# A decoder block on Trainium2: the FFN input's first eight tiles transposed by transfers, output tiles in four bank pairs

## The edit

Tiles 0 to 7 of the FFN's input are no longer transposed by TensorE and copied by VectorE; SyncE issues a transposing transfer for each, as it already does for tiles 8 to 15, into the same `xn2T`. The normalisation of tile i now waits for the transfer of tile i-2, which reads the same buffer. The output projection's tiles use the four bank pairs in turn, (2, 6, 4, 0), and each waits for the tile four before it; before, tiles from 4 on used three pairs. The pieces of `w_down` issued beside the output projection go from eight to four, and the other 18 are issued in the FFN's first half. Left out of the diff are only the declarations of two semaphores that are no longer used.

```diff
--- before.py
+++ after.py
...
@@ -204,7 +204,7 @@
     s_tap1, s_tap0 = sem("s_tap1"), sem("s_tap0")
     s_lsub, s_lmul = sem("s_lsub"), sem("s_lmul")
     s_psum, s_prs, s_post, s_res = sem("s_psum"), sem("s_prs"), sem("s_post"), sem("s_res")
-    s_frs, s_fn, s_x2T, s_act = sem("s_frs"), sem("s_fn"), sem("s_x2T"), sem("s_act")
+    s_frs, s_fn, s_act = sem("s_frs"), sem("s_fn"), sem("s_act")
 
 
 
@@ -235,7 +235,7 @@
 
 
     def bank_o(i):
-        return (2, 4, 0, 6)[i] if i < 4 else 2 * (i % 3)
+        return (2, 6, 4, 0)[i % 4]
 
     def adds(m):
         return 3 * (m // 4) + m % 4
@@ -366,7 +366,7 @@
                 pool.wait_ge(s_ya, 16)
                 for j in range(NYB):
                     pool.wait_ge(d_y[j], 128)
-            while f < (i + 1) // 2:
+            while f < (i + 1) // 2 - 4:
                 pool.dma_start(out=w_down[:, f:f + 1, :], in_=w_down_v[:, f:f + 1, :]).then_inc(d_wd, 16)
                 f += 1
         for n in range(C_F + NWR, len(chunks)):
@@ -424,13 +424,16 @@
 
         for p in range(16):
             unphase(p)
+
+        def xn2_tr(i):
+            sp.wait_ge(s_fn, i + 1)
+            sp.dma_start_transpose(out=xn2T[:, :, i % 8 * 128:(i % 8 + 1) * 128], in_=xn[i % 2][:, :]).then_inc(
+                d_tr[i % 2], 16)
+
+        for i in range(8):
+            xn2_tr(i)
         sp.wait_ge(s_post, 2 * NT)
         sp.dma_start(out=gain_b[:, :], in_=gains_d[3:4, :].partition_broadcast(128)).then_inc(d_gb, 16)
-
-        def xn2_tr(i):
-            sp.wait_ge(s_fn, i + 1)
-            sp.dma_start_transpose(out=xn2T[:, :, (i - 8) * 128:(i - 7) * 128], in_=xn[i % 2][:, :]).then_inc(
-                d_tr[i % 2], 16)
 
         sp.wait_ge(s_bu, 2 * NF)
         xn2_tr(8)
@@ -627,41 +630,28 @@
                     ln_sums(m - 1)
 
 
-        def xn2_tr(i):
-            pe.wait_ge(s_fn, i + 1)
-            if i >= 2:
-                pe.wait_ge(s_x2T, i - 1)
-            else:
-                pe.wait_ge(s_post, 8)
-            transpose_tile(banks[6 + i % 2], xn[i % 2], 128, s_tr2)
-
         pe.wait_ge(d_wo, 64)
         for i in range(NT):
             if i % 4 == 0:
                 pe.wait_ge(s_ya, 12 + i // 4 + 1)
                 for lc in range(4):
                     pe.wait_ge(d_y[(i + lc) % NYB], 32 * (i // 4 + 1))
-            if i >= 7:
-                pe.wait_ge(s_post, 2 * (i - 3) + 2)
-            elif i >= 4:
+            if i >= 4:
                 pe.wait_ge(s_post, 2 * (i - 4) + 2)
             elif i == 0:
                 pe.wait_ge(s_ca, 20)
             elif i == 1:
-                pe.wait_ge(s_ya, 16)
-            elif i == 2:
-                pe.wait_ge(s_cact, 20)
-            else:
                 pe.wait_ge(s_msq, NG)
                 pe.wait_ge(s_var, NG)
+            elif i == 2:
+                pe.wait_ge(s_ya, 16)
+            else:
+                pe.wait_ge(s_cact, 20)
             for dh in range(2):
                 for k in range(KD):
                     mm = pe.matmul(banks[bank_o(i) + dh][:, :], y[:, k, i * 128:(i + 1) * 128],
                                    w_out[:, k, dh * 512:(dh + 1) * 512], start=(k == 0), stop=(k == KD - 1))
                 mm.then_inc(s_mix, 1)
-            if 6 <= i <= 13:
-                xn2_tr(i - 6)
-
 
 
         for hf in range(2):
@@ -672,13 +662,10 @@
                 for t2 in range(2):
                     n = 2 * (hf * NF + f) + t2
                     q = 2 * f + t2
-                    if hf == 0 and q < 4:
-                        pe.wait_ge(s_x2T, 8)
-                        pe.wait_ge(s_post, 2 * NT if q >= 2 else 2 * (NT - 2))
-                    elif hf == 1 and q < 4:
-                        pe.wait_ge(d_tr[0], 32 * t2 + 32)
-                        pe.wait_ge(d_tr[1], 32 * t2 + 32)
-                        pe.wait_ge(s_post, 2 * (NT + 8) if q >= 2 else 2 * (NT + 6))
+                    if q < 4:
+                        pe.wait_ge(d_tr[0], 64 * hf + 32 * t2 + 32)
+                        pe.wait_ge(d_tr[1], 64 * hf + 32 * t2 + 32)
+                        pe.wait_ge(s_post, 2 * (NT + 8 * hf) if q >= 2 else 2 * (NT + 8 * hf - 2))
                     if q >= 4:
                         pe.wait_ge(s_silu, n - 3)
                     proj(bank_a(n), wring[c % NWR], xn2T, t2 * 512, 512, s_ba)
@@ -878,10 +865,8 @@
 
         def xn2_norm(i):
             act.wait_ge(d_h[i], 16)
-            if i >= 10:
-                act.wait_ge(d_tr[i % 2], 16 * (i // 2 - 4))
-            elif i >= 2:
-                act.wait_ge(s_tr2, i - 1)
+            if i >= 2:
+                act.wait_ge(d_tr[i % 2], 16 * (i // 2))
             norm_stats(i, h[:, i, :], xn[i % 2][:, :], 128, F_SS + i, F_STD + i, s_fsq, s_fstd)
 
 
@@ -1153,20 +1138,12 @@
         def xn2_norm(i):
             norm_apply(i, h[:, i, :], xn[i % 2][:, :], 128, F_STD + i, F_RS + i, gain_a[:, :], s_fstd, s_frs, s_fn)
 
-        def xn2_copy(i):
-            j = i % 8
-            dve.wait_ge(s_tr2, i + 1)
-            tp = banks[6 + i % 2][:, :].bitcast(BF16).rearrange("p (k t) -> p k t", k=KD)
-            dve.tensor_copy(xn2T[:, :, j * 128:(j + 1) * 128], tp[:, :, :]).then_inc(s_x2T, 1)
-
         dve.wait_ge(d_gb, 16)
         dve.wait_ge(d_ga, 32)
         for i in range(NT):
             post_norm(i, bank_o(i), h[:, i, :], M_SH, M_ST, M_STD, M_RS)
             if 4 <= i < 12:
                 xn2_norm(i - 4)
-            if 6 <= i <= 13:
-                xn2_copy(i - 6)
         for hf in range(2):
             for q in range(2 * NF):
                 n = 2 * NF * hf + q
```

More of the change, by code:

```diff
@@ L190, in build_nc @@
     s_bc, s_bh, s_bb = sem("s_bc"), sem("s_bh"), sem("s_bb")
-    s_mix, s_tr2 = sem("s_mix"), sem("s_tr2")
+    s_mix = sem("s_mix")
     s_ba, s_bu, s_down = sem("s_ba"), sem("s_bu"), sem("s_down")
```

## The program it belongs to

```python
h = concat([meta, x])
xn = rms_norm(h, pre_mix_norm)
b_gate, c_gate, h_a, glu_val, glu_gate = split(xn @ w_in)          # 5 x 512
y_a = b_gate * causal_depthwise_conv(c_gate * h_a, conv_a_w)        # 3 taps
z = causal_depthwise_conv(glu_val * sigmoid(glu_gate), conv_b_w) + conv_b_bias   # 31 taps
y_b = silu(layer_norm(z, ln_b_gain, ln_b_bias))
h = h + rms_norm(concat([y_a, y_b]) @ w_out, post_mix_norm)         # output projection
xn = rms_norm(h, pre_ffn_norm)                                      # the FFN's input
ff = (silu(xn @ w_gate) * (xn @ w_up)) @ w_down                     # width 2816
out = (h + rms_norm(ff, post_ffn_norm))[16:]
```

## Where the time went without the edit

| | before |
|---|---|
| time, median of 3 runs (lowest to highest) | 722.25 us (719.83 to 722.82) |
| the profiled execution's own time | 719.65 us |
| its span on the slowest core, core 4 (all cores) | 718.1 us (712.2 to 718.1) |
| TensorE busy | 699.8 us, 97% |
| VectorE, ScalarE, GpSimd busy | 288.7, 233.0, 132.5 us |
| granted TensorE clock, per core | 0.993 to 0.999 |

### One profiled run, no edit

One profiled execution on the slowest core, in us unless ns is written; L12 is line 12 of the kernel. 1 busy time (PEld: TensorE's weight loads), 2 busy tenths in 40 slices (PEclk: granted clock), 3 DMA queues, 4 the chain that ended last, 5 costly groups with the idle time before them and its releaser, 6 DMA issues.

```text
span 718.1 us, 11489 instructions; the slowest of 8 cores (712.2 to 718.1 us)
## 1 busy us (share of the span) xinstructions
PE 699.8 (97%) x3889; PEld 329.9 (46%) x3889; DVE 288.7 (40%) x492; ACT 233.0 (32%) x520; POOL 132.5 (18%) x257
## 2 busy tenths in 40 slices
PE   6999999999999999999999999999999999999996
PEld 4554554544444444444444444444444444444442
DVE  3556734788867841211112344423111211113332
ACT  5436444564566531111111333212111111112111
POOL 3354750110022232222211100001111111000000
PEclk9999999999999999999999999999999999999999
DMA  7999773655449999777754543314545455201111
GB/s 187 212 233 207 152 163 90 104 90 108 74 78 190 189 182 163 123 108 123 116 84 70 87 86 88 89 59 88 75 73 86 66 85 74 44 1 59 60 58 58
DMA packets 51469, 76.86 MB, mean 107 GB/s; under 512 B 14147, under 2 KB 26563, under 8 KB 51412
## 3 DMA queue, kind: packets, MB, share of 16 engines
q0 software_dynamic: 23648, 48.97, 42.6%
q1 hardware_dynamic: 27764, 27.16, 14.0%
HBM read 90.92 MB, written 8.39 MB: 138 GB/s over the span
## 4 chain that ended last, share of the span: by engine, by line
PE 83%; DMA 7%; issue 3%; DVE 3%; ACT 2%; SPq 1%; DVEq 0%; ACTq 0%; POOLq 0%
PE bank L455 58%; PE bank L703 21%; DMA sb_y<-x 5%; PE bank L659 2%; DMA sb_h<-x 2%; PE bank L532 2%; SPq L405 1%; ACT sb_xn L710 1%; ACT sb_h L873 1%; PE bank L462 1%; DVE sb_h L1149 0%; DVE sb_xn2T L1160 0%; SPq L383 0%; DVE sb_xn L938 0%; DVE sb_sq L1075 0%
## 5 line engine op out<-in xcount | busy, mean ns | idle before, releaser
L455 PE MATMUL bank<-sb_xn2T,sb_wr 128*128 128x512 bf16 x1408 | 304.2, 379 | 0.0
L455 PEld LDWEIGHTS bank<-sb_xn2T,sb_wr 128*128 128x128 bf16 x1408 | 137.7, 98 | 166.1 <-issue 0.2
L1178 DVE TENSOR_TENSOR sb_actb<-bank,sb_sring 128x512 bf16<-128x512 f32 x88 | 60.9, 692 | 238.1 <-PE bank L455 236.8
L703 PE MATMUL bank<-sb_w_down,sb_actb 128*128 128x512 bf16 x704 | 152.3, 379 | 0.0
L902 ACT ACTIVATE sb_sring<-bank 128x512 f32<-128x512 f32 x88 | 52.6, 598 | 243.1 <-PE bank L455 243.1
L703 PEld LDWEIGHTS bank<-sb_w_down,sb_actb 128*128 128x128 bf16 x704 | 68.9, 98 | 83.0
L455 PE MATMUL bank<-sb_xnT,sb_wr 128*128 128x512 bf16 (+1 forms) x448 | 85.9, 349 | 0.0
L259 POOL DMA_DIRECT2D sb_wr<-w_gate x44 | 23.2, 528 | 274.5 <-PE bank L455 269.7
L455 PE MATMUL bank<-sb_xnT,sb_w_out 128*128 128x512 bf16 x256 | 58.6, 379 | 1.2 <-DVE sb_xnT L948 1.2
L455 PEld LDWEIGHTS bank<-sb_xnT,sb_wr 128*128 128x128 bf16 x448 | 38.6, 97 | 44.7 <-issue 0.8
L659 PE MATMUL bank<-sb_w_out,sb_y 128*128 128x512 bf16 x256 | 56.7, 379 | 0.1
(11 more groups left out here) (103 smaller groups left out, 468.0 us busy)
## 6 DMA issues: line engine op xcount, KB each, us to landing
sb_wr<-w_gate POOLq DMA_DIRECT2D x44, 256.0 KB, 3.9
sb_wr<-w_up POOLq DMA_DIRECT2D x44, 256.0 KB, 4.8
sb_y<-x SPq DMA_DIRECT2D x16, 512.0 KB, 10.3
sb_h<-x POOLq DMA_DIRECT2D x16, 512.0 KB, 9.7
out<-sb_h SPq DMA_DIRECT2D x15, 512.0 KB, 2.6
sb_w_down<-w_down POOLq DMA_DIRECT2D x22, 256.0 KB, 7.2
sb_g4mem<-sb_gt SPq DMA_DIRECT2D x64, 67.0 KB, 3.9
sb_g4mem<-sb_gt POOLq DMA_DIRECT2D x64, 67.0 KB, 3.5
```

Of the source, the lines that this page charges most:

```text
L455: mm = pe.matmul(bank[:, 0:ncol], w[:, k, :], src[:, k, col0:col0 + ncol], start=(k == 0), stop=(k == KD - 1))
L703: mm = pe.matmul(banks[bank_d(g) + dh][:, :], actb[:, f, j * 128:(j + 1) * 128], w_down[:, f, dh * 512:(dh + 1) * 512], start=(f == 0), st ...
L1178: dve.tensor_tensor(out=actb[:, f, t2 * 512:(t2 + 1) * 512], in0=bank_u(n)[:, :], in1=sring[n % 2][:, :], op=ALU.mult).then_inc(s_act, 1)
```

## On the chip

Run time went up by 4.0%.

The kernel after takes 749.05 us (median of 4, 743.96 to 750.98), the kernel before 721.04 us beside it. The ratio is 1.0398, 95% interval 1.0371 to 1.0426: slower by about 28 us. The profiled execution took 743.96 us; its slowest core is core 2, with a span of 742.4 us, against 718.1 us before.

The account below looks back on a forecast made before the run. The prediction took TensorE as the limit: at most 4.7 us saved before the FFN, less 0.3 us, starts the FFN 4.3 us earlier, so 722.25 becomes 718.0 us, range 715.8 to 724.5.

Parts of the forecast that it names:

- TensorE sets the time: From the first output-projection matmul (195.51 us) to the FFN's first (255.81), TensorE almost never pauses; both FFN halves follow its pace.
- at most 4.7 us can be won before the FFN: Output projection: without TensorE's eight transposes, its 256 matmuls take 55.6 us and could end near 251.1 instead of 255.81.
- four bank pairs and the later loads of w_down cost nothing: Projection and FFN: bank pairs let TensorE run further ahead; later w_down loads lie under 150 us of matmuls.
- two normalised tiles take one landing plus 3.1 us: Normalisation before the FFN: each tile needs the buffer two before; 3.1 us runs from ScalarE's square to VectorE's multiply's end.
- the 7.2 that VectorE needs: VectorE's loop in the projection: about 3.6 us a tile after the change, down from 4.2, so 7.2 for two.
- took off 0.3 us: Deduction from the 4.7 us gain before the FFN, leaving its start 4.3 us earlier, near 251.5.
- a landing beside the x loads takes 4.5 to 5 us: Transposing transfers during the projection: estimated landing of 4.5 to 5 us on engines saturated by the accumulating x loads.
- the undisturbed 3.0 us: Landing of an undisturbed transposing transfer, which would make 6.1 us for two tiles, under VectorE's 7.2.
- landings of 8 us: Strongest rival: transposes queue behind x loads, four links of 11.1 us, FFN start near 261, 727.5 us; slower outcome 0.18.
- the sum: Whole kernel: FFN starts 4.3 us earlier, a gain kept to the end, so 722.25 becomes 718.0 us.

## Review

### Why the prediction was wrong

The main cause of the 28 us: the eight transposing transfers share the 16 transfer engines with the loads that add x onto h. The longest of them lands in 17 to 23 us, where one alone lands in 3 us. With two buffers for the normalised tiles, ScalarE stood still for 32.4 us of landings on the slowest core, VectorE behind ScalarE, and TensorE behind VectorE. With the x loads cut to 64 of 1024 columns and nothing else changed, the kernel after took 714.98 us (ratio 0.9923), and no landing was longer than 5.7 us; with them whole it took 749.05 (1.0398). The same cut in the kernel before changed nothing (ratio 0.9996).

- **That TensorE sets the time, and that at most 4.7 us can be won before the FFN: right.** With the x loads cut, the 256 matmuls of the projection ran in one piece of 55.42 us, the stretch from the projection's first matmul to the FFN's took 55.3 us on the slowest core against 60.3 before, and the kernel was 0.8% (about 5.5 us, interval 3.3 to 7.7) faster than before.
- **That four bank pairs and the later loads of w_down cost nothing: right as far as it was tried.** The w_down move alone measured a ratio of 0.9982 (0.9957 to 1.0007), and with the x loads cut the new bank order ran through the projection without a pause. The bank order was not tried alone with the x loads whole.
- **That two normalised tiles take one landing plus 3.1 us: right as a mechanism.** The chain of waits after the change shows three landings, of 16.46, 12.03 and 14.77 us, with 3.6 us between the first two and 6.8 us between the other two, where the chain goes through two tiles. One step was loose: with the 4.5 to 5 us that the prediction gave a landing, two tiles take 7.6 to 8.1 us, above the 7.2 that VectorE needs for them, and it took off 0.3 us for that without working it out.
- **That a landing beside the x loads takes 4.5 to 5 us: this is the step that failed.** It was the undisturbed 3.0 us with a little added, and the three landings on the path took 16.5, 12.0 and 14.8 us. The trace of the kernel before says that the software queue took 104.4% of the engines' time in this stretch, and I did not ask how two queues divide engines that are full. Two ways were seen.
- **One way is turns.** In the kernel before with eight more transposes that nothing in the projection waits for, 1010 packets of one queue went with 1011 of the other in 16 us. A transpose is 1056 packets of 256 bytes, so it waits for 1056 packets of about 2.9 KB, 16.7 us by that rate. The packets could have been counted ahead: before the change, one transpose and part of a store beside it showed 1072 packets under 512 bytes. The Trainium skill, "DMA: Bandwidth & Descriptors", section "Queues, rings and completion order", has it that an engine goes round its queues packet by packet, typically 9 to 17 descriptors to a packet; the equal counts of this run agree with the turns, and show one 256-byte record to a turn instead of a group.
- **The other way is time lost in the engines, which was not thought of at all.** In some stretches both queues crawl. In a run with six buffers instead of two for the normalised tiles the engines were busy 119.6% and 12.0% of 10 us for 38 GB/s, against about 200 GB/s with the equal counts. It makes the x loads late too (one took 20.0 us in the kernel after). In the kernel after, the first long landing shows no equal turns: 1689 transposing packets went with 534 of the other queue in its 16.5 us, and in 4 us of it only 79 GB/s were moved. So equal turns do not explain that landing, and that its 16.46 us lie near their 16.7 us is luck. How much of the 28 us each way has was not separated. Writing x instead of adding it, at the same size, took 725.8 us (ratio 1.0090 against 1.0398), so more than half of the loss goes with the addition.
- **That a slower outcome would come from landings of 8 us, with 727.5 us: right in kind, half in size.** The prediction named this as its strongest rival and had the transposes queue behind the loads of x. The chain had three long landings and not four, but of 12 to 16 us, and the FFN started 21.3 us later on the slowest core instead of 5.
- **More buffers are no cure.** With six, TensorE ran 224 of the projection's 256 matmuls in one piece, but the last transposes landed later still, TensorE waited 26.4 and 23.2 us in the FFN, and the time was 773.19 us. With SyncE letting only one transpose be under way at a time it took 756.8 us, with the crawl still there.
- **What follows from TensorE's standing still was not in the sum.** After a pause of 12.3 us its granted clock was 0.74 for 8 us, and from the FFN's start to the end the kernel took 3.0 us more than before, 0.8 us of it a wait for weights. Inside the projection the clock was 0.55 and 0.75 after two pauses, and the matmuls took 60.1 us of work against 55.4 at full clock. This 4.7 us is as much as the transposes taken off TensorE had cost.

Still open: what makes the engines crawl, and why six buffers make it longer. It is there with one transpose under way, and on one core of the run that writes x over h (a landing of 15.8 us, 0.18 MB of x moved in 4 us), so it needs neither two transposes nor the addition. In that run the other cores' longest landings were 6.4 to 13.2 us. Holding the later x loads back until the FFN has begun was not tried.

### What to carry to other kernels

Before a transfer goes onto a path that waits for it, look at what the transfer engines do in that very stretch, and count packets as well as bytes: in the run where both queues kept going, the one of 256-byte packets passed one for each packet of about 2.9 KB. Such a count is a warning and no forecast, as the engines also lost time in a way that no count shows. A landing time may be taken only from a stretch with the same company. Work that TensorE does in 0.61 us a tile, without leaving the chain, can be cheaper than a free engine that is not free at that moment.

### What the runs showed of the hardware

- A transposing transfer of a 128x1024 bf16 tile is 1056 packets, 21 ns each when nearly alone (with the x loads cut, the eight transposes' 8448 packets took 27.4% of 16 engines over 40 us), so 1.4 us of all engines; it lands in 3.0 us when undisturbed. By the Trainium skill, "Advanced Engine Details and Errata", section "X-Bar Transpose (TRN2)", transposing transfers are as fast as regular ones; here, before the change, they moved 197 to 224 GB/s in the slices that they had alone, and the store ahead of them 390 to 416, so the measurement does not bear it out for a transfer from SBUF to SBUF. The slices (6.3 us in 40, core 4, 450.7 to 457 us):

```profile
GB/s 416 390 416 390 260 26 26 26 146 208 224 218 216 210 203 197 69 0 0 0 0 0 0 0 0 0 0 0 0 0 0 0 0 0 0 0 0 0 0 0
DMA packets 1148, 0.57 MB, mean 91 GB/s; under 512 B 1072, under 2 KB 1072, under 8 KB 1148
```

- Loads that add into SBUF and transposes in the same engines can slow each other far below the sum of their parts: with six buffers for the normalised tiles a transposing packet took 191 ns from 260 to 270 us on core 0, nine times the figure alone.
- Two loads of the same 512 KB, with and without the addition: 9.7 us to land in the kernel before, in a full queue, against 5.0 us in the kernel that wrote x over h.
- TensorE's granted clock after waits of 6.0, 3.4 and 12.3 us was 0.55, 0.75 and 0.74 for the next 6 to 8 us; 16 matmuls of 128x512 took 6.5 us at 0.55 and 3.6 us at full clock.
